# Pointwise sums fed block by block, a home for the first result tile, narrower output products, refitted lists

### What is the reference?

```python
def conformer_conv(glu_a, glu_b, conv_w, conv_b, ln_g, ln_b, w_pw, b_pw):
    u = glu_a * jax.nn.sigmoid(glu_b)
    u = lax.conv_general_dilated(u, conv_w..., padding=[(CONV_WIDTH - 1, 0)], feature_group_count=D_CONV) + conv_b
    u = jax.nn.silu(layer_norm(u, ln_g, ln_b))
    return u @ w_pw + b_pw

def reference(...):
    mod = (jax.nn.silu(c) @ w_ada + b_ada)[:, None, :]
    shift, scale, gate = jnp.split(mod, 3, axis=-1)
    h = x * (1.0 + scale) + shift
    q, k, v, g_attn, glu_a, glu_b, g_conv = jnp.split(h @ w_in, SPLIT_POINTS, axis=-1)
    y_attn = banded_sink_attention(q, k, v, rel_bias, sinks) * jax.nn.silu(g_attn)
    y_conv = conformer_conv(glu_a, glu_b, ...) * jax.nn.silu(g_conv)
    y = jnp.concatenate([y_attn, y_conv], axis=-1) @ w_out
    return layer_norm(ALPHA * x + gate * y, ln_g, ln_b)
```

### What was edited?

The first four pointwise outputs of the first half are summed side by side in four banks: for each z block kc, four matmuls, one to each bank (row PWk), as soon as that block is there; the other four outputs follow as before. The first result tile (residual input and result) gets memory of its own (xh, where hT was) and is loaded ahead of the pointwise products; the tile sq4 moves to where the normalized conv tiles were. WO is 32 rows of 512 columns in place of 16 rows of 1,024, with EW split into EM (multiply by the gate, 512 wide) and EA (add, 1,024 wide). The lists come from a model in which every kind of row has a lead of its own, and the orders of slabs and chains are others.

```diff
-SLABS = [("G", 0), ("G", 1), ("K", 0), ("Q", 0), ("G", 2), ("A", 1), ("M", 0), ("Q", 1), ("M", 1), ("G", 3),
-         ("V", 0), ("G", 4), ("A", 0), ("M", 2), ("Q", 2), ("G", 5), ("M", 3), ("Q", 3), ("M", 4), ("G", 6),
-         ("A", 2), ("M", 5), ("G", 7), ("A", 3), ("M", 6), ("C", 3), ("C", 2), ("C", 0), ("M", 7), ("C", 1)]
+SLABS = [("G", 0), ("G", 1), ("K", 0), ("M", 0), ("Q", 0), ("G", 2), ("A", 1), ("Q", 1), ("M", 1), ("V", 0), ("G", 3), ("G", 4), ("A", 0), ("M", 2), ("Q", 2), ("M", 3), ("G", 5), ("Q", 3), ("M", 4), ("G", 6), ("A", 2), ("M", 5), ("G", 7), ("A", 3), ("M", 7), ("M", 6), ("C", 3), ("C", 0), ("C", 2), ("C", 1)]
-NARROW = ("M", 7)
-CHAINS = [(0, 0), (1, 0), (0, 1), (1, 1), (3, 2), (2, 2), (4, 2), (6, 0), (5, 0), (7, 0), (5, 1), (7, 1), (6, 1)]
+NARROW = ('C', 2)
+CHAINS = [(0, 0), (1, 0), (0, 1), (1, 1), (7, 0), (4, 2), (2, 2), (3, 2), (5, 2), (6, 0), (6, 1), (7, 1)]
...
+AHEAD = dict(EA=3.15, EM=0.06, EV=0.55, Gb=0.13, H=0.64, K=0.6, LS=0.4, MU=3.25, NMN=3.63, PV=0.24, PW=4.0, PWk=1.8, RD=-0.23, S=0.4, SD=0.55, SQ=-3.69, TP=0.4, TS=0.1, VA=1.45, VB=0.41, W=1.82, WO=-1.59, conv=-0.6, gsa=1.53, gsb=3.86, mred=-0.14, slab=-0.21, wout=2.91, wpw=-0.57)
+TABLE_AHEAD = 0.36
...
-    bonus = dict(S=0.4, TP=0.4, PV=0.4, LS=0.4, PW=4.0)
...
-                key = start - bonus.get(row[0], 0.0) if eng == "pe" else start if eng == "dma" else start + (
-                    0.6 if row[0] == "conv" else -0.5 if row[0] in ("VA", "VB") else 0.0) + (0.7 if tab not in (None, state["table"]) else 0.0)
+                kind = row[1][0] if row[0] == "act" else row[0]
+                key = start - AHEAD.get(kind, 0.0) + (TABLE_AHEAD if tab not in (None, state["table"]) else 0.0)
...
+    xh = sb("xh", [128, D], F32, o_hT + 28672)
+    sq4 = sb("sq4", [128, D], BF16, o_P + 8192)
...
     def tile_at(t, lo, n):
+        if t == 0:
+            return rows(xh, lo, n)
...
             e.dma_start(out=gate_bc[:, :], in_=bass.AP(gsc_d, 0, [[0, 128], [1, D]])).then_inc(d_gb, 16)
+            e.dma_start(out=tile_at(0, 0, D), in_=xs_d.ap()[0:128, :]).then_inc(d_xh, 16)
             e.wait_ge(s_pw, 8)
-            for t8 in range(2):
+            for t8 in (1, 4):
...
+                elif kind == "PWk":
+                    kc = row[1]
+                    if kc == 0:
+                        e.wait_ge(d_wpw, 32)
+                        e.wait_ge(s_vb2, 1)
+                        for prev in ring["wide"]:
+                            free_bank(prev)
+                    e.wait_ge(s_z, kc + 1)
+                    for f in range(4):
+                        ins = e.matmul(psf[:, f * 512:(f + 1) * 512], lhsT=wpwb[kc // 4][:, kc % 4, f * 128:(f + 1) * 128],
+                                       rhs=zT[:, kc, 0, 0:512], start=(kc == 0), stop=(kc == 7), skip_group_check=True)
+                        if kc == 7:
+                            ins.then_inc(s_pw, 1)
...
                 elif kind == "WO":
-                    t8, hf = n // 2, n % 2
-                    base = wo_base[n % 3]
+                    t8, ng = n // 4, n % 4
+                    at = wo_base[(n // 2) % 3] + (n % 2) * 512
...
-                    e.wait_ge(s_yc, 8 if n < 8 else 16)
+                    e.wait_ge(s_yc, 8 if n < 16 else 16)
...
-                elif kind == "EW":
+                elif kind == "EM":
...
+                    e.tensor_tensor(out=tg_sb[(n // 2) % 2][:, (n % 2) * 512:(n % 2 + 1) * 512], in0=psf[:, at:at + 512],
+                                    in1=gate_bc[:, cs], op=ALU.mult).then_inc(s_em, 1)
+                elif kind == "EA":
...
                     e.scalar_tensor_tensor(out=tile_at(t8, hf * 1024, 1024), in0=tile_at(t8, hf * 1024, 1024),
-                                           scalar=float(ALPHA), in1=rows(tm, 0, 1024), op0=ALU.mult, op1=ALU.add,
-                                           accum_out=rsum[:, t8 % 2, hf:hf + 1]).then_inc(s_r, 1)
+                                           scalar=float(ALPHA), in1=rows(tg_sb[hf], 0, 1024), op0=ALU.mult, op1=ALU.add,
+                                           accum_out=rsum[:, t8 % 2, hf:hf + 1]).then_inc(s_ea, 1)
```

More of the change, by code:

```diff
@@ L66, in units_of @@
     return [(typ, idx, ci, tg) for ci in range(2) for tg in range(2)]
-PE_US = dict(unit=3.46, V=1.78, M=1.02, Gs=0.83, S=0.5, TP=0.46, PV=0.45, LS=0.45, PW=1.73, WO=6.9)
+PE_US = dict(unit=3.46, V=1.78, M=1.02, Gs=0.83, S=0.5, TP=0.46, PV=0.45, LS=0.45, PW=1.73, PWk=0.87, WO=3.45)
 ACT_US = dict(unit=0.5, V=0.4, Gs=0.2, c0=1.14, BP=0.75, E1=1.5, H=0.72, E2=1.3, EV=0.91, LT=1.03, MU=0.55, SD=1.2,
@@ L72 @@
 DVE_US = dict(glu=0.6, gsa=0.18, gsb=0.17, MX=0.74, NM=0.14, DN=0.15, RD=0.1, Y=0.34, VA=0.6, VB=0.6,
-              TS=0.6, TM=0.6, W=0.75, mred=0.1, tap=1.2, half=0.65, EW=2.8, NMN=0.25, FO=5.4)
+              TS=0.6, TM=0.6, W=0.75, mred=0.1, tap=1.2, half=0.65, EM=0.67, EA=1.25, NMN=0.25, FO=5.4)
+AHEAD = dict(EA=3.15, EM=0.06, EV=0.55, Gb=0.13, H=0.64, K=0.6, LS=0.4, MU=3.25, NMN=3.63, PV=0.24, PW=4.0, PWk=1.8, RD=-0.23, S=0.4, SD=0.55, SQ=-3.69, TP=0.4, TS=0.1, VA=1.45, VB=0.41, W=1.82, WO=-1.59, conv=-0.6, gsa=1.53, gsb=3.86, mred=-0.14, slab=-0.21, wout=2.91, wpw=-0.57)
+TABLE_AHEAD = 0.36
 TABLE_US, HOP, STEP, MB_US, X_US = 1.28, 0.35, 0.18, 3.1, 1.6
@@ L82, in stage_order @@
     fin, where = {}, {}
-    order = dict(pe=[], act=[], dve=[], dma=[])
-    clock = dict(pe=0.0, act=0.0, dve=0.0, dma=4 * MB_US + 8 * X_US)
+    order = dict(pe=[], act=[], dve=[], dma=[], sp=[])
+    clock = dict(pe=0.0, act=0.0, dve=0.0, dma=4 * MB_US + 8 * X_US, sp=0.0)
     units = FIRST + SECOND + BURST + THIRD + [u for s_ in SLABS[NRES:] for u in units_of(s_)]
@@ L110, in next_bank @@
     def next_bank(row):
+        if row[0] == "PW" and row[1] < 8:
+            return (4, 5, 0, 1)[row[1] - 4]
         if row[0] == "pe" and row[1] in BANKS:
@@ L171, in needs @@
                     "Y": [("PV", i)] + evacs("A", lambda u: u[1] == g)}[k]
-        n = row[1]
+        n = row[1] if len(row) > 1 else 0
         if k == "LT":
@@ L190, in needs @@
             return [("TM", n)]
+        if k == "PWk":
+            first = [("VB", 0)] + [free_of(ring["last"][b]) for b in range(4)] if row[1] == 0 and ("Z", 0) in fin else []
+            return [("Z", row[1]), ("wpw", 0), ("wpw", 1)] + first
         if k == "PW":
             late = ([("VB", 1)] + ([("W", n - 2)] if n >= 10 else [])) if n >= 8 else []
-            return [("Z", 8 * (n // 8) + 7), ("wpw", 0), ("wpw", 1)] + late
+            return [("Z", 8 * (n // 8) + 7), ("wpw", 0), ("wpw", 1)] + ([("PWk", 7)] if n < 8 else late)
         if k == "WO":
[L195 to L199, removed]
+            if ("PW", 7) not in fin:
+                return [("PW", 7)]
+            banks = [("EM", n - 6)] if n >= 6 else [free_of(ring["last"][(2, 3, 4, 5, 0, 1)[n]])]
+            return banks + [("PW", 7), ("W", 7 if n < 16 else 15)] + [("wout", kc) for kc in range(KC)]
+        if k == "bc":
+            return [("mred", 7), ("pe", units[-1])]
+        if k == "bc2":
+            return [("conv", r, 30, p) for r, p in CHAINS]
+        if k == "xt":
+            return [("pe", units[-1])] if n == 0 else [("PW", 7 if n in (1, 4) else 15)] + ([("FO", n - 4)] if n > 4 else [])
+        if k == "EM":
+            return [("WO", n), ("bc",)] + ([("EA", n // 2 - 2)] if n >= 4 else [])
+        if k == "EA":
+            return [("EM", 2 * n), ("EM", 2 * n + 1), ("xt", n // 2)]
         if k == "NMN":
-            return [("EW", 2 * n + 1)] + ([("FO", n - 2)] if n >= 2 else [])
+            return [("EA", 2 * n + 1)] + ([("FO", n - 2)] if n >= 2 else [])
         if k == "SQ":
-            return [("NMN", n)] + ([("FO", n - 2)] if n >= 2 else [])
+            return [("NMN", n), ("Z", 15)] + ([("FO", n - 2)] if n >= 2 else [])
         if k == "FO":
@@ L215, in ready @@
         if row[0] == "pe" or row[0] == "PW" and row[1] < 8:
+            if row[0] == "PW" and ("Y", 31) not in fin:
+                return None
             prev = ring["last"].get(next_bank(row))
@@ L235, in us_of @@
             return PE_US[k]
+        if eng == "sp":
+            return 3.0
         if eng == "dma":
@@ L246, in stage_order @@
     chains = [dict(r=r, p=p, j=1) for r, p in CHAINS]
-    todo["pe"] += [("PW", n) for n in range(8)]
+    side = [("PWk", kc) for kc in range(8)] + [("PW", n) for n in range(4, 8)]
+    todo["pe"] += side
     piece_after = {}
@@ L258, in stage_order @@
         pe=[todo["pe"], [("S", i) for i in range(32)], [("TP", i) for i in range(32)], [("PV", i) for i in range(32)],
-            [("LS", n) for n in range(16)], [("PW", n) for n in range(8, 16)], [("WO", n) for n in range(16)]],
+            [("LS", n) for n in range(16)], [("PW", n) for n in range(8, 16)], [("WO", n) for n in range(32)]],
         act=[[("act", u) for u in units if u[0] not in ("Ga", "M")], [("H", kc) for kc in range(KC)], c0_rows] +
@@ L265, in stage_order @@
             [[(k, i) for i in range(32)] for k in ("MX", "RD", "Y")] +
```

(83 more changed lines are left out.)

### Where does the old version spend its time?

One profiled execution on the slowest core, in us unless ns is written; L12 is line 12 of the kernel. 1 busy time (PEld: TensorE's weight loads), 2 busy tenths in 40 slices (PEclk: granted clock), 3 DMA queues, 4 the chain that ended last, 5 costly groups with the idle time before them and its releaser, 6 DMA issues.

```text
span 699.3 us, 11335 instructions; the slowest of 8 cores (689.0 to 699.3 us)
## 1 busy us (share of the span) xinstructions
PE 540.0 (77%) x3746; PEld 267.8 (38%) x3746; DVE 487.5 (70%) x741; ACT 310.4 (44%) x685; POOL 54.1 (8%) x95
## 2 busy tenths in 40 slices
PE   0111104399999999999999999999939797999980
PEld 0111102145444457444545545444413342444430
DVE  1000000079999979999999999999997388477773
ACT  1111111145312367529988979998670145012111
POOL 2211113011000000000000000000210000000000
PEclk9999998589999999999999999999978998999995
DMA  8999999989933853347097363636799751165212
GB/s 138 191 193 191 188 187 194 186 237 160 174 65 68 149 94 62 63 90 142 3 177 126 61 122 61 120 62 121 98 108 118 150 190 50 72 240 199 102 60 120
DMA packets 22296, 89.76 MB, mean 128 GB/s; under 512 B 4288, under 2 KB 5472, under 8 KB 15712
## 3 DMA queue, kind: packets, MB, share of 16 engines
q0 software_dynamic: 13840, 76.58, 58.5%
q1 hardware_dynamic: 8400, 12.46, 6.0%
HBM read 139.00 MB, written 8.79 MB: 211 GB/s over the span
## 4 chain that ended last, share of the span: by engine, by line
PE 56%; DMA 25%; ACT 7%; issue 5%; DVE 4%; POOL 1%; DVEq 0%; ACTq 0%; POOLq 0%
PE psf L662 36%; DMA wb<-wada 14%; PE psf L837 12%; DMA woutb<-wout 5%; DMA wres<-wslabs 4%; DMA wb<-wslabs 2%; PE psf L706 2%; PE psf L772 2%; ACT P L924 1%; ACT Pb L934 1%; PE psf L760 1%; PE psf L784 1%; ACT L924 1%; PE psf L673 1%; DVE vT L1067 1%
## 5 line engine op out<-in xcount | busy, mean ns | idle before, releaser
L1067 DVE SCALAR_TENSOR_TENSOR vT<-uT,cpk,vT 128x512 f32<-128x512 f32 (+1 forms) x390 | 316.0, 866 | 3.9 <-ACT vT L900 1.0
L662 PE MATMUL psf<-hT,wb 128*128 128x512 bf16 (+1 forms) x1344 | 264.3, 352 | 1.1 <-DMA wb<-wslabs 1.1
L662 PEld LDWEIGHTS psf<-hT,wb 128*128 128x128 bf16 x1344 | 115.1, 98 | 132.1 <-issue 6.5
L662 PE MATMUL psf<-chl,wb 128*128 128x2 bf16 x768 | 23.4, 164 | 103.5 <-DMA wb<-wada 103.5
L1015 DVE COPY mtmp<-psf 128x2 f32<-128x2 f32 x16 | 2.6, 160 | 122.3 <-PE psf L662 122.3
L854 ACT ACTIVATE hT<-xst,modT,s1T 128x640 bf16<-128x640 f32 (+1 forms) x32 | 26.6, 862 | 114.7 <-DVE s1T L1020 83.4
L662 PEld LDWEIGHTS psf<-chl,wb 128*128 128x128 bf16 x768 | 22.4, 101 | 108.4 <-issue 106.7
L837 PE MATMUL psf<-woutb,sgcT 128*128 128x512 bf16 x256 | 60.6, 379 | 2.1 <-DMA woutb<-wout 2.1
L837 PE MATMUL psf<-woutb,yTa 128*128 128x512 bf16 x256 | 60.5, 379 | 1.5 <-DVE sgcT L1128 1.5
L984 ACT ACTIVATE sq<-vT,nmean 128x2048 bf16<-128x2048 f32 x8 | 16.0, 1998 | 81.4 <-DVE nmean L1160 81.4
L924 ACT ACTIVATE P<-psf,nm 128x161 f32<-128x161 f32 x128 | 48.8, 397 | 4.5 <-DVE nm L1075 4.2
(11 more groups left out here) (94 smaller groups left out, 521.2 us busy)
## 6 DMA issues: line engine op xcount, KB each, us to landing
wb<-wada POOLq DMA_DIRECT2D x24, 1024.0 KB, 20.3
wb<-wslabs POOLq DMA_DIRECT2D x19, 1024.0 KB, 10.3
woutb<-wout POOLq DMA_DIRECT2D x16, 512.0 KB, 21.0
vT<-xs SPq DMA_DIRECT2D x8, 1024.0 KB, 8.6
out<-vT POOLq DMA_DIRECT2D x8, 1024.0 KB, 4.4
xst<-xT POOLq DMA_DIRECT2D x8, 640.0 KB, 23.4
xst<-xT POOLq DMA_DIRECT2D x8, 512.0 KB, 31.0
wres<-wslabs POOLq DMA_DIRECT2D x2, 1024.0 KB, 28.8
```

The lines of the kernel that those rows point to most:

```text
L662: ins = e.matmul(out, lhsT=l, rhs=r, start=(i == 0), stop=(i == len(pairs) - 1))
L1067: e.scalar_tensor_tensor(out=acc[:, lo:lo + n], in0=ub[:, 2 + j + lo:2 + j + lo + n], scalar=cpk[:, C_CW + r * 31 + j:C_CW + r * 31 + j + ...
```

### How long did it take before?

| | before |
|---|---|
| median of 3 runs | 699.18 us (697.67 to 699.23) |
| the profiled execution's own time | 700.84 us |
| span of the profiled core (core 3 of 8) | 699.3 us |
| spans of the eight cores | 689.0 to 699.3 us |
| TensorE matmul busy | 540.0 us (77%) |
| VectorE busy | 487.5 us (70%) |
| ScalarE busy | 310.4 us (44%) |
| TensorE's wait for zT (L975) | 16.9 us in 2 waits |
| last output matmul ends | 679.4 us |
| gate multiply of 128x512 (L1144) | 32 times, 683 ns each |

### What was expected?

TensorE was taken as saturated to about 510 us, then waiting for zT and output weights. Gains of 8.5 + 1.5 + 0.7 = 10.7 us, 9.5 kept for losses elsewhere, gave 689.5 us, from 681 to 699.5.

### Did it help?

Change in run time: -1.1%.

The changed kernel takes 690.98 us (690.06 to 691.34, 4 runs), the kernel before 698.79 us: ratio 0.9889, 95% interval 0.9871 to 0.9906, or 7.8 us saved. Some executions show one die at a lower granted clock and take over 750 us; every kernel time in this document is the median of the others. The profiled span is 688.5 us on core 0 (before: 699.3 us on core 3); the eight cores end between 680.3 and 688.5 us, before between 689.0 and 699.3.

A forecast was written before the change was run, and what follows sets the result against it.

The forecast's parts named there:

- The side-by-side pointwise sums by themselves are worth almost nothing, as the output weights set the start.: Before the output products: starting four pointwise sums with the first z block gains almost nothing, since output weights land at 549.1 us.
- the products end near 536 us, 7 us sooner: First half's pointwise products: half of the 64 matmuls move inside the 12.33 us wait for zT, ending 7 us sooner.
- Up to about 510 us the reordering moves the time little.: Stretch up to about 510 us: TensorE is saturated and the change only reorders its work, so the time moves little.
- The weights land near 540 us, as some loads leave about 10 us sooner.: Output weight loads: some leave about 10 us sooner into engines not full; output products start 8 to 9 us sooner.
- The wait before the second half shrinks from 4.6 us to about 3.: TensorE's wait for the second half of zT may shrink, gate vector and first tile being there sooner; 1.5 us in the sum.
- The tail shortens by 0.7 us.: End of the kernel: the finer last product saves half of a pair of multiplies, 0.7 us.
- 8.5 + 1.5 + 0.7: Gains summed: earlier output products, shorter wait before the second half, shorter tail; 10.7 us, of which 9.5 was kept.
- VectorE could run dry under the new chain list, and the second half of z come later.: Strongest opposing case: VectorE, nearly full up to 540 us, runs dry and TensorE stands longer: 704 us; slower given 0.13.

### Why was the prediction right in its total, and wrong in three steps?

The forecast was 689.5 us, in a range of 681 to 699.5; the kernel took 690.98 us against 698.79 before. The total held by luck: two terms that were wrong leaned in opposite directions.

**The main cause of the measured gain is that the gate vector is finished one stage earlier.** Its last two slabs now both come before the four C slabs; the last one stood among them. With that reordering alone the kernel before went from 698.69 to 693.37 us, 5.3 us of the change's 7.8; no run isolates what brought the other 2.5. It acts in two ways. First, the gate rows are there when VectorE comes to them: before, it stood 9.8 us for them in its fixed order, ahead of the statistics of the second half, and TensorE then stood 4.62 us for zT and worked on at low clock. With the reordering kept, the small write early and only the rows held back again, both waits returned (10.45 and 4.31 us) and the ratio to the kernel before went from 0.9923 to 0.9975, about two thirds of that gain; the two ratios are from two chips. Second, the 8 KB write of the vector no longer runs beside the output weights: with the reordering alone, the last five weight loads left at the same time as before (510.16 and 510.05 us) and the last took 25.5 us to land in place of 36.9. With only that write put back late in the changed kernel, the last weights were there 16.5 us later and the kernel took 706.59 us; the write was then faster, and did more harm, than in the kernel before.

Point by point:

- *The side-by-side pointwise sums by themselves are worth almost nothing, as the output weights set the start.* Right: with the side-by-side sums held back until all z blocks are there, the kernel took 691.01 us. That the products end near 536 us, 7 us sooner, was right as well: the first output product came at 537.50 us, and at 544.66 with the sums held back. Of the 9.7 us by which the wait before the pointwise products shrank (12.33 to 2.67), 6.4 are the sums', as it is 9.05 us with them held back. The rest is projection work that ends later (TensorE's wait begins at 517.95 us, before at 513.83), which also made the sums start at 520.62 us and not at 519.4.
- *Up to about 510 us the reordering moves the time little.* Wrong: TensorE is done with that work 4.1 us later, and the last five weight loads leave 7.6 us later (517.64, before 510.05). Two gate slabs in a row leave TensorE 14.73 us busy of 20 from 440 to 460 us, at a granted clock of 0.67. What that cost in the end is not shown: with the two slabs set apart the stall went, but the attention ended 7.9 us later and the kernel took 699.90 us.
- *The weights land near 540 us, as some loads leave about 10 us sooner.* This is the step that failed. They landed at 544.97 us, 4.2 us sooner than before in place of 9, and none of their loads left sooner (the first of the last twelve at 493.80 in place of 491.45 us, the last five at 517.64 in place of 510.05). Nor were the DMA engines free to take more: their share was 1.04 from 500 to 510 us already in the kernel before. The loads were faster under way: the last took 25.1 us in place of 36.9, since the small write was out of their way. The write and its 57.0 us were in the trace of the kernel before and not in the sum.
- *The wait before the second half shrinks from 4.6 us to about 3.* Right in direction and in its main reason, the gate vector being there sooner, but mis-sized at 1.5 us, the third step that was wrong. The wait went entirely, and with it the low clock: from the last weights' use to the last output product it is 130.3 us before (549.16 to 679.4) and 124.2 us after (544.97 to 669.2), a term of 6.1 us. Of the two reasons given, the gate vector carried it; with the first tile loaded late instead, VectorE had no wait for it.
- *The tail shortens by 0.7 us.* Right: from the last output product to the end of the span 19.9 us before, 19.3 us after.
- The sum was 8.5 + 1.5 + 0.7; the traces give 4.2 + 6.1 + 0.6 = 10.9 us for the profiled cores, whose spans differ by 10.8 us. The medians of all runs differ by 7.8 us.
- *VectorE could run dry under the new chain list, and the second half of z come later.* VectorE did fall to 13.51 us busy of 20 from 440 to 460 us, where TensorE ran dry too (before 19.39), but it is 20.00 us busy of 20 from 480 to 500 us, and the second half of z was there without a wait of TensorE.

### What carries over to other kernels?

A wait that a change removes is worth only what lies between it and the next thing that was already on its way: look at the landing of the transfers behind it first. Look also for tiny transfers inside a stretch of large ones, by issue and landing and not by their share of the engines, and make what they carry early. In a fixed order, ask for each engine what stands behind its first wait: here a wait of VectorE for 8 KB of data held TensorE 30 us later.

### What did the runs show of the hardware?

- A write of 2,048 single floats to DRAM, issued as one transfer, took 57.0 us in the kernel before, 36.0 us in the changed kernel and 16.2 us with the write put back late. When it was fastest it did the most harm: in 16 us the weight loads beside it moved 0.20 MB instead of 2.34 MB, while the write's own packets took 5.8% of the engines' time. With the write at 57.0 us the loads moved 1.85 MB in 16 us. Why the same write is sometimes fast and sometimes slow was not tried.
- The last twelve weight loads, 512 KB each as they stand in memory, from the first issue to the last landing over the eight cores (last issue and its time to landing added): 52.3 to 59.4 us in the kernel before, with the small write beside them, and 41.9 to 45.5 us with the gate slabs alone moved, without it. In the changed kernel, which loads a 1 MB tile beside them, it is 48.4 to 51.2 us, with the side-by-side sums held back 47.8 to 49.8, and with the write put back late 58.7 to 70.3. Without the tile's load it is 45.8 to 48.8 us, but on another chip.
- After a wait of 4.50 us for weights TensorE's granted clock was 0.83 over the window from 540 to 550 us in the changed kernel; a group of eight output products behind the wait took 2.81 us in place of 1.89.
